# A two-block decoder kernel: DeltaNet tables of both tiles at once, another ab product, output-projection units and value pairs at other places

## What was changed

- The ab product takes the 8 weight columns as the stationary operand and gives 8 x 256; VectorE copies it, and two transposes bring it back.
- DeltaNet: the row tables of both tiles are computed first, the beta rows come before the key products, and the second tile uses other banks (0 and 1 instead of 6 and 7). `lower` is decay x beta rows, then x key products.
- The splits of the stick values' group move: one behind each tile's tables, two to levels 2 and 3 of the inverse.
- Stick-breaking: the value pairs stand at steps 0, 1 and 8, 9; two pairs (before: one) stand behind the output projection. Both tiles of a pair share a bank and are read by one operation. The first units of the output projection stand in the last steps and between the head sums and the head spread; DeltaNet's part of the projection's input is split early.
- The table load for the root comes after the squares; pads move `hid_hi`, `hid_lo` and others; the scratch for dynamic DMA is set to 2048.

```diff
-MEM_OPEN, MEM_KEPT = 2, 2
+MEM_OPEN, MEM_KEPT = 2, 4
+VALUE_BANKS = (2, 3, 1, 3)
-STICK_ACCS, STICK_TURNS = ((0, 1), (2, 3)), ((4, 5), (6, 7))
+STICK_ACCS, STICK_TURNS = ((0, 5), (2, 3)), ((4, 5), (6, 7))
-STICK_VALUES = (2, 3, 5, 6, 8, 9)
+STICK_VALUES = (0, 1, 8, 9)
+GDN_TURNS, GDN_ROWS = ((6, 7), (0, 1)), (5, 3)
...
+        mem_pad = sb("mem_pad", [P, 496])
+        stage_pad = sb("stage_pad", [P, 40])
-        hid_pad = sb("hid_pad", [P, 40], F32, ffn_mem)
+        hid_pad = sb("hid_pad", [P, 32], F32, ffn_mem)
-        hid_lo_pad = sb("hid_lo_pad", [P, 136], F32, ffn_mem)
...
-            for t in range(TT):
-                cut = slice(t * P, (t + 1) * P)
-                mm = three(bank[4][:, t * 8:t * 8 + 8],
-                           [(x_hi[:, k, cut], x_lo[:, k, cut], ab_now_hi[:, k * 8:k * 8 + 8],
-                             ab_now_lo[:, k * 8:k * 8 + 8]) for k in range(KT)])
-            mm.then_inc(sems["ab_ps"], 1)
+            three(bank[4][0:8, 0:TOK], [(ab_now_hi[:, k * 8:k * 8 + 8], ab_now_lo[:, k * 8:k * 8 + 8], x_hi[:, k, :],
+                                         x_lo[:, k, :]) for k in range(KT)]).then_inc(sems["ab_ps"], 1)
...
                     for hd in range(GDN_HEADS):
                         mm = nc.tensor.transpose(bank[b][:, hd * P:(hd + 1) * P], gdn[:, first + hd, cut], c("ident"))
                     mm.then_inc(sems["tok_ps"], 1)
...
+                pe_gate_rows(G_LOG, t, bank[GDN_ROWS[t]], c("chunk_cum")).then_inc(sems["row_ps"], 1)
...
+            for t in range(TT):
+                cut = slice(t * P, (t + 1) * P)
+                if t:
+                    pe.wait_ge(sems["lower"], E.after("lower", 1))
+                pe_gate_rows(G_BETA, t, bank[4], c("ident")).then_inc(sems["row_ps"], 1)
+                pe_token_pair(E, 6, 6, 2, x_hi, x_lo, (t,), [bank[2][:, tile_cut(n)] for n in range(TT)])
                 pe.wait_ge(sems["kv_scaled"], E.after("kv_scaled", 3 * t + 3))
+                for b, first in zip(GDN_TURNS[t], (4, 0)):
+                    for hd in range(GDN_HEADS):
+                        mm = nc.tensor.matmul(bank[b][:, hd * P:(hd + 1) * P], lhsT=gdn[:, 4 + hd, cut],
+                                              rhs=gdn[:, first + hd, cut], start=True, stop=True)
+                    mm.then_inc(sems["row_ps"], 1)
...
-                    if lev < 2:
-                        split_lo(E, E.mid(6, 2 * lev + t))
+                if lev in (2, 3):
+                    split_lo(E, E.mid(6, lev))
...
+                if i == SB_HEADS + 2:
+                    pe_stick_out(E, 0)
...
+            pe_stick_out(E, 1)
             pe_head_sums(E, 1, SB_DIM)
+            pe_stick_out(E, 2)
             pe_head_spread(E, 1, SB_DIM)
+            for j in range(3, KT):
+                pe_stick_out(E, j)
...
-                        pe_residual(E, 2, 11, SB_ORDER, STICK_ACCS, opened, nothing)
-                        pe.wait_ge(sems["h_ready"], E.state(2) * PARTS + 2)
-                        pe_mem_values(E, KT // 2 - 1, 0)
+                        for t in range(TT):
+                            pe_mem_values(E, 2, t)
                         pe_turn_scaled(E, 1, STICK_TURNS)
-                        pe_mem_values(E, KT // 2 - 1, 1)
-                        pe.wait_ge(sems["mem_ev"], E.after("mem_ev", MEM_UNITS))
+                        for t in range(TT):
+                            pe_mem_values(E, 3, t)
                         pe_cross(E)
...
-    nc = bacc.Bacc("TRN2", target_bir_lowering=False, num_devices=1)
+    nc = bacc.Bacc("TRN2", target_bir_lowering=False, num_devices=1, dynamic_dma_scratch_size=2048)
```

More of the change, by code:

```diff
@@ L322, in build @@
         vnew = gdn[:, 4:8, :]
+        ab_rows = inv_t[0:8, 0, 0:TOK]
         xq = sb("xq", [P, KT, TOK], F32, cross)
@@ L462, in feature_block, with token_pair @@
             return three(out, [(*w_tile(s, k), xh[:, k, :], xl[:, k, :]) for k in range(KT)])
-        def token_pair(first, xh, xl, at, tiles=range(TT)):
+        def token_pair(first, xh, xl, outs, tiles=range(TT)):
             two = slice(first, first + 2)
             for t in tiles:
-                cut, out = slice(t * P, (t + 1) * P), bank[at + t]
+                cut, out = slice(t * P, (t + 1) * P), outs[t]
                 for r in range(KT):
@@ L473, in token_pair @@
                         if t < TT - 1 or r < KT - 1 or n < 2:
-                            nc.tensor.matmul(out[:, 0:2 * P], lhsT=x[:, r, cut], rhs=w[:, two, row], start=r + n == 0,
+                            nc.tensor.matmul(out, lhsT=x[:, r, cut], rhs=w[:, two, row], start=r + n == 0,
                                              stop=r == KT - 1 and n == 2)
@@ L478, in token_pair, with pe_token_pair @@
                                  stop=s == 1).then_inc(block_done[first + s], 1)
-        def pe_token_pair(E, group, ev, first, xh, xl, tiles=range(TT)):
+        def pe_token_pair(E, group, ev, first, xh, xl, tiles=range(TT), outs=None):
             u = E.mid(group, first)
+            outs = outs or [bank[first + t][:, 0:2 * P] for t in range(TT)]
             for i in range(2 if 0 in tiles else 0):
@@ L484, in pe_token_pair, with pe_lead @@
                 pe.wait_ge(bank_free[first + i], E.evac(ev))
-            token_pair(u % SLOTS, xh, xl, first, tiles)
-        def pe_lead(E, group, ev, xh, xl, part):
+            token_pair(u % SLOTS, xh, xl, outs, tiles)
+        def pe_lead(E, group, ev, xh, xl, part, rest):
             for s in range(LEAD):
@@ L525, in token_rows, with pe_residual_unit, pe_residual @@
             return three(out, [(xh[:, k, cut], xl[:, k, cut], *w_rows(s, r)) for r, k in enumerate(rows)], start, stop)
-        def pe_residual(E, st, group, order, accs, opened, between):
-            u0 = E.mid(group)
-            for j in range(KT):
[L532 to L536, removed]
-                for t in range(TT):
[L538 to L543, removed]
+        def pe_residual_unit(E, group, order, accs, j, opened, between):
+            i, hf = divmod(j, 2)
+            kp, u = order[i], E.mid(group) + j
+            pe.wait_ge(*w_ready(E, u))
+            opened(i, hf)
+            for t in range(TT):
+                if j == KT - 1 and t == TT - 1:
+                    between()
+                mm = token_rows(u % SLOTS, x_hi, x_lo, (2 * kp, 2 * kp + 1), t, bank[accs[hf][t]][:, :], i == 0, i == 3)
+                if i == 3 and t == 0:
+                    mm.then_inc(sems["sum_ps"], 1)
+            mm.then_inc(block_done[u % SLOTS], 1)
+        def pe_residual(E, group, order, accs, opened, between):
+            for j in range(KT):
+                pe_residual_unit(E, group, order, accs, j, opened, between)
         def dve_sum(E, st, hf, t, accs, scale, last):
@@ L946, in pe_mem_values @@
                 pe.wait_ge(*w_ready(E, u + j))
-            out, cut = pe_mem_bank(E, KT + 2 * n + t), slice(t * P, (t + 1) * P)
+            if n < 2 and t == 0:
+                pe.wait_ge(sems["mem_ev"], E.after("mem_ev", KT - 1 + n))
+            out, cut = bank[VALUE_BANKS[n]][:, tile_cut(t)], slice(t * P, (t + 1) * P)
             for k in range(KT):
@@ L967, in act_mem_values, with act_mem_next @@
             for t in range(TT):
[L968 to L973, removed]
+                act.wait_ge(*unit_done(E, E.mem_unit(KT + 2 * n + t)))
+            nc.scalar.activation(xv[:, :, n * 2 * P:(n + 1) * 2 * P], heads(bank[VALUE_BANKS[n]][:, :], TT),
+                                 ACT.Copy).then_inc(sems["mem_ev"], 1)
+        def act_mem_next(E, j):
+            split_hi(E, E.mem_unit(j))
         def dve_mem_unit(E, j):
@@ L1033, in dve_mem_spare, with pe_gate_rows @@
             return spare
+        def pe_gate_rows(kind, t, out, rhs):
+            for hd in range(GDN_HEADS):
+                mm = nc.tensor.matmul(out[:, hd * P:(hd + 1) * P],
+                                      lhsT=gate[:, kind, 4 * t + hd:4 * t + hd + 1].broadcast_to([P, P]), rhs=rhs, start=True,
+                                      stop=True)
+            return mm
         def pe_gdn(E):
             pe_group(E, 4, 4, 0, x_hi, x_lo)
+            pe.wait_ge(sems["ab_sb"], E.after("ab_sb", 1))
+            for t in range(TT):
+                mm = nc.tensor.transpose(bank[4][:, 8 * t:8 * t + 8], ab_rows[:, t * P:(t + 1) * P], c("ident", 0, 8)[0:8, :])
+            mm.then_inc(sems["ab_tp"], 1)
             for i in range(4):
@@ L1069, in pe_gdn @@
                 cut = slice(t * P, (t + 1) * P)
-                if t:
-                    pe.wait_ge(sems["lower"], E.after("lower", 2 * t))
-                for b, first in ((6, 4), (7, 8)):
+                for b, first in zip(GDN_TURNS[t], (4, 8)):
+                    if t:
+                        pe.wait_ge(bank_free[b], E.evac(6) + 1)
                     for hd in range(GDN_HEADS):
@@ L1085, in pe_gdn @@
-                mm.then_inc(sems["row_ps"], 1)
-                pe_token_pair(E, 6, 6, 2, x_hi, x_lo, (t,))
```

(139 more changed lines are left out.)

63 lines of the change are left out of this document (23 added, 40 removed).

## The program it belongs to

```python
def first_block(...):                      # DEPTH = 2, x: 256 tokens x 1024
    for l in range(DEPTH):
        h = h + 0.5 * swiglu_ffn(rms_norm(h, ffn1_norm[l]), ffn1_w_in[l], ffn1_w_out[l])
        h = h + hybrid_mixer(rms_norm(h, mix_norm[l]), ...)
        h = h + memory_cross_attention(rms_norm(h, xattn_norm[l]), rms_norm(mem, mem_norm[l]), ...)
        h = h + 0.5 * swiglu_ffn(rms_norm(h, ffn2_norm[l]), ffn2_w_in[l], ffn2_w_out[l])

def hybrid_mixer(xn, w_in, ...):
    sb_qkv, gdn_qkv, gdn_z, gdn_a, gdn_b = split(xn @ w_in)      # a, b: 4 columns each, "ab"
    sb = rms_norm(stick_breaking_attention(q, k, v))             # 8 heads of 64
    gq, gk, gv = silu(causal_depthwise_conv(gdn_qkv))            # 4 heads of 128
    beta = sigmoid(gdn_b);  g = -exp(a_log) * softplus(gdn_a + dt_bias)
    go = rms_norm(gated_delta_rule(gq, gk, gv, g, beta)) * silu(gdn_z)
    return concatenate([sb, go]) @ w_out

def gated_delta_rule(q, k, v, g, beta):                          # chunks of 64
    g = cumsum(g);  decay = tril(exp(g_i - g_j))
    lower = strict_tril((k * beta) @ k.T * decay)                # triangular solve with lower + 1
    qk = tril(q @ k.T * decay)
    # then a scan over the chunks with a 128 x 128 state for each head

def memory_cross_attention(xn, memn, w_q, w_kv, w_o):
    k, v = split(memn @ w_kv);  return softmax(q @ k.T / 16) @ v @ w_o
```

## Baseline

| what | value |
|---|---|
| median of 3 runs | 2796.67 us |
| profiled execution, its own time | 2789.85 us |
| its span | 2788.0 us |
| TensorE products (PE) | 2689.6 us busy, 96% of the span |
| VectorE (DVE) / ScalarE (ACT) / GpSimd (POOL) | 55% / 50% / 9% busy |
| chain that ended last | PE 87%, DVE 7%, ACT 4%, issue 2% |
| one low split (L442) / one high split (L428) | 1240 ns / 1057 ns |
| granted TensorE clock, mean | 0.984 |

### One profiled run, no edit

How to read it: one execution, slowest core, us unless ns; L and a number is a source line. 1 busy time by engine, 2 the same in 40 slices (tenths; PEclk the granted TensorE clock), 3 DMA queues, 4 the chain that set the end, 5 groups by cost and what they waited for, 6 DMA issues and landing times.

```text
span 2788.0 us, 39499 instructions
## 1 busy us (share of the span) xinstructions
PE 2689.6 (96%) x14976; PEld 2304.6 (83%) x14976; DVE 1529.0 (55%) x2109; ACT 1383.2 (50%) x2167; POOL 239.2 (9%) x147
## 2 busy tenths in 40 slices
PE   8999998999999999899999999999999999999998
PEld 6889887888888898787888889778888888888887
DVE  5566624455555664455556546456555555556554
ACT  5456335454544552445445445455545444456543
POOL 0100201000000002100010000442000000243000
PEclk9999999999999999999999999999999999999999
DMA  6554212355555441144755554224555554323553
GB/s 246 187 177 158 83 46 98 121 177 185 196 188 183 158 143 47 61 144 132 219 186 182 183 188 155 96 99 151 189 182 183 186 188 159 121 91 125 193 188 136
DMA packets 117803, 427.54 MB, mean 153 GB/s; under 512 B 13004, under 2 KB 14796, under 8 KB 117132
## 3 DMA queue, kind: packets, MB, share of 16 engines
q1 hardware_dynamic: 117152, 424.59, 45.0%
q10 hardware_dynamic: 492, 0.69, 0.1%
HBM read 423.79 MB, written 1.44 MB: 153 GB/s over the span
## 4 chain that ended last, share of the span: by engine, by line
PE 87%; DVE 7%; ACT 4%; issue 2%; DMA 0%; POOL 0%; ACTq 0%; DVEq 0%; SPq 0%
PE bank L454 72%; DVE lo_slots L442 2%; PE bank L1545 2%; PE bank L474 2%; ACT hi_slots L428 1%; PE bank L646 1%; PE bank L1592 1%; PE bank L1561 1%; PE bank L952 1%; PE bank L1109 1%; PE bank L593 1%; PE bank L1120 1%; DVE x_lo L625 1%; PE bank L839 0%; ACT junk L561 0%
## 5 line engine op out<-in xcount | busy, mean ns | idle before, releaser
L442 DVE TENSOR_TENSOR lo_slots<-raw,hi_slots 128x1024 fp32r<-128x1024 f32 x740 | 914.2, 1240 | 789.9 <-ACT hi_slots L428 789.9
L428 ACT ACTIVATE hi_slots<-raw 128x1024 fp32r<-128x1024 f32 x788 | 830.4, 1057 | 667.2 <-PE bank L454 647.0
L454 PE MATMUL bank<-hi_slots,x_hi 128*128 128x512 f32 x1600 | 635.5, 397 | 13.0 <-DVE x_lo L625 7.7
L454 PE MATMUL bank<-hi_slots,x_lo 128*128 128x512 f32 x1600 | 626.4, 391 | 0.0
L454 PE MATMUL bank<-lo_slots,x_hi 128*128 128x512 f32 x1600 | 625.3, 391 | 0.0
L454 PEld LDWEIGHTS bank<-hi_slots,x_hi 128*128 128x128 f32 x1600 | 302.1, 189 | 75.9 <-issue 11.7
L454 PEld LDWEIGHTS bank<-hi_slots,x_lo 128*128 128x128 f32 x1600 | 301.4, 188 | 63.6
L454 PEld LDWEIGHTS bank<-lo_slots,x_hi 128*128 128x128 f32 x1600 | 302.3, 189 | 59.6
L454 PE MATMUL bank<-x_hi,hi_slots 128*128 128x256 f32 x1152 | 335.8, 291 | 6.1 <-DVE lo_slots L442 4.2
L454 PE MATMUL bank<-x_lo,hi_slots 128*128 128x256 f32 x1152 | 328.9, 286 | 0.0
L454 PE MATMUL bank<-x_hi,lo_slots 128*128 128x256 f32 x1152 | 328.5, 285 | 0.0
(11 more groups left out here) (314 smaller groups left out, 3134.9 us busy)
## 6 DMA issues: line engine op xcount, KB each, us to landing
raw<-w_full SPq DMA_DIRECT2D x792, 512.0 KB, 3.3
bias_mem<-bias_rows SPq DMA_DIRECT2D x8, 288.0 KB, 5.8
mem<-mem_t SPq DMA_DIRECT2D x2, 1024.0 KB, 8.0
const<-consts SPq DMA_DIRECT2D x1, 1664.0 KB, 6.9
h<-x_t SPq DMA_DIRECT2D x1, 1024.0 KB, 5.3
final<-finals SPq DMA_DIRECT2D x2, 512.0 KB, 7.2
out_t<-h SPq DMA_DIRECT2D x4, 256.0 KB, 2.3
bias_rows<-junk ACTq DMA_DIRECT2D x1, 384.0 KB
```

The source lines that it names most:

```text
L428: nc.scalar.activation(w_hi[s], raw[s][:, :], ACT.Copy).then_inc(hi_ready[s], 1)
L442: nc.vector.tensor_tensor(w_lo[s], raw[s][:, :], w_hi[s].bitcast(F32), ALU.subtract).then_inc(lo_ready[s], 1)
L454: mm = nc.tensor.matmul(out, lhsT=a, rhs=b, start=start and n == 0, stop=stop and n == len(passes) - 1)
```

## On the chip

New time over old: 0.9825, so faster.

The changed kernel took 2749.42 us (median of four runs, 2746.84 to 2753.72) against 2798.29 us: a ratio of 0.9825, 95% interval 0.9806 to 0.9843, so about 49 us faster. The profiled execution took 2746.84 us by its own time. The one of before, with 2789.85 us, lay some 7 us under its own median, so the two traces show 42.9 us between their spans. I use traces for the place of a gain and ratios for its size.

The account below looks back on a forecast made before the run. TensorE was taken to set the end, with 87% of the chain. Terms of 15.5 us a layer were taken as 13, so 26 for two layers: 2771 us from 2798.29, range 2755 to 2793.

Parts of the forecast that it names:

- the second tile's wait: DeltaNet: the second tile no longer waits for the first tile's finished lower matrix, 1.5 us a layer.
- the splits: First levels of DeltaNet's inverse: two weight splits on the chain move into VectorE work beside TensorE, 2.3 us a layer.
- the early units: Stick-breaking: output-projection units of 2.15 us each fill TensorE's 3.0 us wait before the head sums, per layer.
- the wait for the first log terms: Stick-breaking: TensorE's wait of 4.7 us a layer is filled by a value pair.
- The discount: Per layer of the mixer, 15.5 us was cut to 13, as filling one wait exposes the next.
- The terms of the waits: TensorE's mixer waits per layer: 1.5 us for DeltaNet's second tile, 4.7 for first log terms, 3.0 before head sums.
- the ab term: Projections: ab falls from about 7.8 to 2.9 us a layer; about 4.9 saved, counted as 4 for copy and transposes.
- The DeltaNet term: DeltaNet up to the inverse: 1.5 us for the second tile and 2.3 us for two weight splits, 3.8 a layer.
- The value pair: Behind the output projection: two tiles of 2.94 us, perhaps hidden in the norm wait, but splits delay the norm; not summed.

## Looking back

### Why the prediction had the right direction and too small a size

**Outcome.** The forecast was 2771 us, 2755 to 2793, some 26 us gained; it became 2749.42 us, 49 us gained, beyond the fast end. The main cause of the gain is TensorE kept at work, and in part at its full clock, in the mixer of both layers of the first block, in three places. With all output-projection units put back behind the head spread alone, the kernel took 2762.81 us (0.9881 of before, where the whole change has 0.9825); with DeltaNet's old order alone 2763.47 us (0.9884); with the narrow ab product alone 2760.75 us (0.9883). Each is worth about 16 us by the ratios (some 7 us to either side, an estimate from the intervals); by the traces it is 14.3, 10.0 and 11.0 us for both layers. The moved addresses alone gave 1.0001.

**Where it was right.** It named TensorE's waits in that mixer as the place, the ab product, the second tile's wait, the splits and the early units as the sources, and nothing in the FFN or the second block. Of the ab product, the second tile with the splits, and the early units the runs show a cost when each is put back, though not in the size forecast; the wait for the first log terms of stick-breaking is gone from the trace, but was not put back alone.

**The discount failed.** The terms summed to 15.5 us a layer, and I cut this to 13, "as filling one wait exposes the next". The layers became 20.3 us shorter by the traces, so the cut made the miss 2.5 us a layer larger. Waits did grow (TensorE's for the causal products of GpSimd from 3.3 to 5.6 us in the first layer), but by less than what the terms left out.

**The terms of the waits left out the clock.** They counted the waits alone. But TensorE ran at half clock behind a wait: the head sums and the spread took 3.58 + 3.68 us before (granted clock 0.50) and 1.68 + 1.90 after, 3.7 us a layer that stood in no term. Put back behind the wait, they took 3.49 + 3.33 us at a granted clock of 0.54. Only the ab term held half-clock products, as its price came from a measured run. The page "TensorE: Matmul & The Clock Gate" of the Trainium skill (Part 1, What's actually happening) says that the clock takes only the full and the half rate; by that rule the 0.54 is a stretch mostly at half, and the traces agree, with products of 256 columns in the projections stepping either 0.119 or 0.213 us.

**The ab term:** 4 us forecast (4.9 counted, less something for the copy and the transposes), 5.5 measured with the narrow products put back. The 7.8 us that I counted for the old form was not all ab: the 48 narrow products took 7.0 us, and the 15 wide ones behind them ran at half clock, 3.1 us where 1.8 is their time at full clock. The term took that for a cost of ab without seeing why, and the new form came out cheaper than the 2.9 us reckoned: 24 products of 256 columns took 2.7 us, hardly more than half of what 48 products of 8 columns would take at full clock (0.111 us each, 5.3 us). The section LDWEIGHTS (loading the stationary operand) of "TensorE: Matmul & The Clock Gate" in the Trainium skill has the load take its columns over 1.2 GHz; an estimate from that is 107 ns for 128 columns. The trace is near it at full clock, with a step of 111 ns for products of 8 moving columns, but at half clock the step was 213 ns, and the measurement decides.

**The DeltaNet term:** 3.8 us forecast (1.5 for the second tile's wait, 2.3 for the splits), 5.0 measured at full clock and 6.6 where the clock fell. The order of the tables is worth 3.3 us, more than the one wait of 1.5 us: 1.2 us more of TensorE's waits went with it, for the gates and in the first levels of the inverse, and 0.6 us of its busy time. The splits are worth 1.7 us at full clock, less than the 2.3 us counted. The row of 2.29 us that I read as two splits is one, which took that long where one takes 1.24 us on average.

**The early units:** 3.0 us forecast for the wait before the head sums, 6.3 and 8.0 us measured in the two layers with the units put back behind the spread. This is the term that was furthest off. Of it 3.6 us are waits (in the first layer 1.8 for the last causal products, 1.1 before the head sums, 0.7 before the spread) and the other 2.7 and 4.4 us are the clock. The unit was also mis-sized: I divided a chain row of 17.22 us of output-projection products by eight units, but its 72 products are six units of 12, so a unit takes 2.9 us, not 2.15. The chain leaves the row where ScalarE is released, not where the work ends. A count in a chain row is to be checked against the program before it is divided.

**The value pair** behind the output projection: I said that it may be hidden there but that its splits delay the norm, and left it out of the sum. To leave it out was right: with the pair back in the loop the kernel took 2745.74 us, 0.9824 of before and no slower. It costs 2.7 us in the loop and 3.7 us behind it, so it was not hidden there, and its splits do not stand on the chain: TensorE works without a stop from 434 us to the cross attention.

**The rest of stick-breaking.** Of the 10.8 and 11.0 us that it gained in the two layers, 4.5 and 3.0 are left beside the early units. The largest term of the sum, the wait of 4.7 us for the first log terms, is one candidate, and alone it counted more than this rest; the table load of 1.28 us ahead of the squares and the early splits are others. These were not tried one by one, so how the rest divides stays open.

### What to carry to other kernels

Price a wait of TensorE, or a run of narrow products, with the granted clock of the stretch behind it: where it reads below 1.00, filling the wait can give back the time at half clock too. Independent work between short, dependent products was worth 6.3 and 8.0 us here where it filled 3.6 us of waits. A term taken from a row of the chain needs its count of products checked against the program, and a flat discount for "the next wait" is a guess: here 15.5 us were counted, 13 forecast and 20.3 measured. A difference of 2 us between two traces is to be sought in stretches that nobody edited, too, as the clock can fall there in one execution and not in another.

### What the runs showed of the hardware

- TensorE's clock fell without any wait: in 48 back-to-back products of 8 columns the step went from 0.111 to 0.213 us behind some 30 of them, and the 256-column products behind stepped 0.213 us for 3 us before they came back to 0.119.
- A product with 8 stationary and 256 moving columns stepped 0.114 us, about as long as one with 128 stationary columns (0.119 us), and the clock stayed at 1.00.
- The same code differs with the clock from one layer or execution to the next: DeltaNet's old order took 62.61 us at a granted 1.00 and 64.21 us at 0.95 in the two layers of one run, and an unedited stretch of the stick-breaking loop 34.05 us at 0.90 in the changed kernel and 35.98 us at 0.81 in the one with all output-projection units behind the head spread.
- Moving `hid_hi`, `hid_lo` and nearly all other buffers by up to about 2 KB changed the time by a factor of 1.0001 (0.9991 to 1.0010).
